# One page step of four moved from a tile's head loop to its begin, in the latent attention of a two-layer decode step

## The chip, the cores and the metric

The kernel runs on one core of a Trainium2 chip. The metric is device time in microseconds (us) of one whole execution; several runs are summed up by their median.

## What is computed

Two trunk layers for 512 prompt rows and 8 samples of 4 new rows: RWKV-7 time mixing and latent attention (8 heads), a PEER mixer, an mLSTM layer, a second PEER mixer. The change lies in the latent attention of the first layer. Prompt rows attend to each other, causally; the samples attend to 4096 past rows each, which lie in a paged cache of 128-row pages (32 pages a sample), and to their own new rows. The part of the reference that matters, for the samples:

```python
def one(args):
    pt, ql, qp, cn, kn = args
    cp = ckv_pool[pt].reshape(-1, KV_LORA)      # 256 wide
    kp = kpe_pool[pt].reshape(-1, QK_ROPE)      # 32 wide
    s_past = (jnp.einsum('qhc,kc->hqk', ql, cp) + jnp.einsum('qhr,kr->hqk', qp, kp)).astype(jnp.float32) * SM_SCALE
    ...
    p = jax.nn.softmax(jnp.concatenate([s_past, s_new], -1), axis=-1).astype(cp.dtype)
    return (jnp.einsum('hqk,kc->qhc', p[..., :n_past], cp)
            + jnp.einsum('hqk,kc->qhc', p[..., n_past:], cn))
```

## The kernel before

`mla_layer` is one stage of the program: its engines start together and the next stage waits for all of them. It goes over five tiles of 128 rows in `ORDER`: first the sample tile (position 0), then the prompt tiles 0 to 3 (positions 1 to 4). Every engine has its own program, written out by hand, and the engines meet at semaphores only.

**A prompt tile t** has a begin and a head loop. In the begin TensorE (PE) turns the normed rows (L1375 to L1381) and the mixed rows of tile t-2 (`out_turn`), makes the queries (L1390), the keys and values of the tile (L1397, L1400), half of the output projection of tile t-2 (`out_part` 0 and 1), turns the queries (L1407) and makes the other half (`out_part` 2 and 3). In the head loop (`i` from 0 to 9) head i gets its scores (L1433), head i-1 its turned probabilities (L1440) and head i-2 its values (L1446), while VectorE (DVE) takes maxima and ScalarE (ACT) exponentials.

**The page steps** are the samples' attention to the cache: two groups of four samples, eight steps a group, each with four pages of each of the four samples; step c (0 to 15) has scores "s" (`scores`, L1299, 12 products), a turn of the exponentials "t" (`turn_probs`, L1311, 4) and values "v" (`values`, L1334, 16). `steps_after(t, i)` says which of them follow iteration i of the head loop of tile t, and all engines take them from this list. Before, four steps stand in each head loop: with scores at i = 1, 3, 5, 7, turns at 2, 4, 6, 8 and values at 3, 5, 7, 9.

**The loads.** The pages of one sample in one step are a unit: four DMAs of keys (144 KB each, L1235, issued by SP) and four of values (128 KB each, L1205, issued by POOL). Both have a ring of six units, so that a step (four units) can be loaded ahead and half of the next one. A unit is loaded when the one six before it has been used: `sp.wait_ge(ps, ...)` and `eng.wait_ge(gv, ...)`. So after the scores of a step the last two key units of the next step are loaded, then the first two of the step behind it; after the values of a step the same happens on the values' ring. The output weights (1 MB a quarter, `load_out`, L1224) come over ACT's queue in two buffers: two quarters for a tile are issued at i = 3 of the tile before, two in the begin, each when `out_part` has freed its buffer. At step 12 SP also loads 1.5 MB of `x` (L1256), ahead of the keys that follow it.

**Banks.** Steps use bank 6 (scores), 7 (turned) and 0 (values). Before, the begin uses these too: bank 0 for the turned queries' input and the tile's values, 6 and 7 for the tile's keys. So no step could be open in the begin, and PE waits there for the last sum of the steps:

```python
pe.wait_ge(s_add, 1 + 4 * t + t // 2)
```

**The start of the stage.** DVE's first instruction waits for the rows of norms and constants (`dve.wait_ge(rows_in, 48)`), then squares the sample rows (`squares`, L1649 on), ACT takes roots (L1498), and DVE norms the rows. ACT issues the load of mixed rows and two quarters of the output weights ahead of all this.

Of the kernel before, what the change touches and what calls it, by code (L numbers as in the profile page):

```python
# [22 lines left out]
P = 128  # L23
# [6 lines left out]
SAMP = TILES - 1  # L30
# [1064 lines left out]
def mla_layer(nc, base, A, proj, mixed_a, x, O):  # L1095
# [5 lines left out]
    JB = NPAGE // JP  # L1101
# [6 lines left out]
    with Stage(nc, "mla") as st:  # L1108
# [65 lines left out]

        def steps_after(t, i):

            if i < 1:
                return []
            c = (t * 8 + i - 1) // 2
            u = lambda c: c // JB * STEPS + c % JB + 1  # L1180
            if i % 2 == 0:
                return [("t", u(c))]
            out = []
            if i > 1:
                out.append(("v", u(c - 1)))
                if c % JB == 0:
                    out.append(("end", c // JB - 1))
                    if c == JB:
                        out += [("s", STEPS), ("t", STEPS), ("v", STEPS)]
            if i < 9:  # L1190
                out.append(("s", u(c)))
            return out
# [33 lines left out]
        with nc.Block() as block:  # L1226
# [53 lines left out]
            def _(pe):  # L1280
# [86 lines left out]
                for pos, t in enumerate(ORDER):  # L1367
                    pe.wait_ge(norm, pos + 1)
                    if pos:
                        pe.wait_ge(ql_kept, 7)  # L1370
                        pe.wait_ge(s_add, 1 + 4 * t + t // 2)
                        if t:
                            pe.wait_ge(tile_ok, t)
                    for i in range(3):
                        turn(bank[:, 0, i * P:(i + 1) * P], cqn[:, i * P:(i + 1) * P], C["ident"])  # L1375
# [9 lines left out]
                    pe.wait_ge(flip_kept, 3 * (pos + 1))  # L1385
                    if pos == 0:
                        pe.wait_ge(wuq_in, 16)
# [4 lines left out]
                    if t < SAMP:  # L1392
                        if t == 0:
                            pe.wait_ge(wkv_in, 32)
                        for h in range(H):
                            for k in range(2):
                                mmul(bank[0:64, 6 + h // 4, h % 4 * P:(h % 4 + 1) * P], wuk[:, k, h * 64:(h + 1) * 64], cT[:, k, :],  # L1397
                                     start=k == 0, stop=k == 1)
                        for k in range(2):
                            mm = mmul(bank[:, 0, :], cT[:, k, :], wuv[:, k, :], start=k == 0, stop=k == 1)  # L1400
                        mm.then_inc(kv, 1)
                    if past >= 0:
                        out_part(past, 0, 1)
                        out_part(past, 1, 1)
                    pe.wait_ge(roped, pos + 1)
# [18 lines left out]
                    pe.wait_ge(kv_kept, 3 * (t + 1))  # L1424
# [37 lines left out]
            def _(act):  # L1462
# [37 lines left out]
                def load_mix(t):  # L1500
                    act.dma_start(mix[:, 0:AW], mixed_a[t * P:(t + 1) * P, :]).then_inc(mix_in, 16)
# [9 lines left out]
                load_mix(0)  # L1511
                for n in range(2):
                    load_out(act, n)
                for pos, t in enumerate(ORDER):
                    if pos == 0:
                        roots(0)
                    past = pos - 2
                    act.wait_ge(flipped, pos + 1)
                    cp(cqT[:, :, :].rearrange("p a b -> p (a b)"), bank[:, 0, 0:3 * P]).then_inc(flip_kept, 1)
                    if t < SAMP:  # L1520
                        cp(cT[:, :, :].rearrange("p a b -> p (a b)"), bank[:, 1, 0:2 * P]).then_inc(flip_kept, 1)
                        if past >= 0:
                            keep_mixed(past, 4)
                        act.wait_ge(kv, t + 1)
                        for i in range(2):
                            cp(KT[0:64, 4 * i:4 * i + 4, t * P:(t + 1) * P], bank[0:64, 6 + i, :].rearrange("p (h x) -> p h x", h=4)).then_inc(kv_kept, 1)
                        cp(Vs[:, t, :], bank[:, 0, :]).then_inc(kv_kept, 1)
                        if past >= 0:
                            for n in (4 * past + 2, 4 * past + 3):
                                load_out(act, n)  # L1530
                    else:
                        cp(knT[:, 0:2, :].rearrange("p a b -> p (a b)"), bank[0:QH, 1, 0:2 * P]).then_inc(flip_kept, 1)
# [49 lines left out]
            def _(dve):  # L1582
# [3 lines left out]
                dve.wait_ge(rows_in, 48)  # L1586
# [87 lines left out]
                def prepare(pos, t):  # L1674
                    for part in range(2):
                        squares(t, part)
                    for part in range(3):
                        norms(pos, t, part)
# [30 lines left out]
                for pos, t in enumerate(ORDER):  # L1709
# [7 lines left out]
                    if past >= 0:  # L1717
                        keep_mixed(past, 5)
                    dve.wait_ge(q_ok, pos + 1)
# [5 lines left out]
                    if t == SAMP:  # L1725
                        dve.wait_ge(ql, 1)
                        V.memset(late[:, :], 0.0).then_inc(pad0, 1)
                        dve.wait_ge(pad0, 1)
                        prepare(1, 0)
                        take([("s", 0), ("t", 0), ("v", 0)])  # L1730
                        continue
                    if past >= 0:
# [1502 lines left out]
```

## Time and profile before

| | |
|---|---|
| median of 3 runs | 4237.89 us (4236.56 to 4241.05) |
| profiled execution | 4231.82 us, of which the span from first to last instruction is 4230.1 us |
| busy share of the span | PE 87%, DVE 59%, POOL 36%, ACT 23% |
| mean granted clock of PE | 0.928 of full speed |
| this stage | from about 579 us to 1061 us of the span |

How to read the rows further below. Rows of the stretches give a stretch of the span, its length, the busy time of PE, PEld (weight loads), DVE, ACT and POOL with instruction counts, the granted PE clock (1 is full speed), the busy share of the 16 DMA engines, and GB/s. Rows of the timeline give start, length, engine, line, operation, the tiles written and read, shape and count (PE counts two passes for a float32 product, so 16 instructions of the kernel are x32), and in brackets how long the engine idled before, and what ended that. Rows of waits give the waiting group, the releaser, the total in us, how often, and the longest. Rows of DMA issues end with the size of one and the median us from issue to landing.

### The profile page before, as it was taken

How to read it: one execution, taken by the hardware profiler on the slowest of the kernel's cores; microseconds unless marked ns; L12 is line 12 of the kernel's file. 1: busy time of each engine (PE TensorE's matmuls, PEld its weight loads, DVE VectorE, ACT ScalarE, POOL GpSimd, SP SyncE). 2: the span in 40 equal slices, each digit the busy share in tenths (PEclk: the TensorE clock that was granted, in tenths of full speed). 3: DMA queues.
4: the chain of work that ended last, by engine and by line, in shares of the span. 5: the costliest groups of instructions: out<-in, count | busy, mean ns of one | idle time of the engine just before them, and what ended most of it. 6: DMA issues, size and time to landing. Idle time of an engine off the chain costs nothing. (4 is left out here: it accounts for less than half of the span.)

```text
span 4230.1 us, 49863 instructions
## 1 busy us (share of the span) xinstructions
PE 3700.6 (87%) x17208; PEld 2783.0 (66%) x17208; DVE 2486.9 (59%) x5436; ACT 991.9 (23%) x2782; POOL 1506.8 (36%) x1332
## 2 busy tenths in 40 slices
PE   9788957677899989889999689958999899899996
PEld 4477844445777767777777445536777677677775
DVE  0155542332598898874555513354897988745556
ACT  0132201122122255430000112211222455410000
POOL 0021213332033566565555200000344656654542
PEclk9898977888999989989999899978999899899998
DMA  3100057786488999999999575414698999999996
GB/s 133 44 14 18 28 162 192 212 227 191 164 315 296 354 398 417 416 396 372 392 400 406 218 264 178 151 52 146 262 343 317 401 416 416 408 380 383 388 406 236
DMA packets 366292, 1154.18 MB, mean 273 GB/s; under 512 B 33602, under 2 KB 157140, under 8 KB 338075
## 3 DMA queue, kind: packets, MB, share of 16 engines
q0 software_dynamic: 159920, 570.80, 35.3%
q1 hardware_dynamic: 180330, 511.00, 33.0%
q10 hardware_dynamic: 25792, 69.21, 4.3%
q8 instruction: 138, 2.26, 0.2%
q14 instruction: 112, 0.91, 0.1%
HBM read 1084.85 MB, written 61.52 MB: 271 GB/s over the span
## 5 line engine op out<-in xcount | busy, mean ns | idle before, releaser
L2079 POOL DMA_INDIRECT peer_ru<-in_u_rows,peer_expert x512 | 777.0, 1518 | 1644.2 <-DVE peer_dot L2395 812.4
L2162 PE MATMUL peer_bank<-peer_xT,peer_u 128*128 128x288 f32 x4096 | 1036.7, 411 | 0.0
L2162 PEld LDWEIGHTS peer_bank<-peer_xT,peer_u 128*128 128x128 f32 x4096 | 778.8, 193 | 207.7 <-issue 0.8
L2395 DVE CUSTOM_DVE_ANT_0 peer_ru<-peer_ru,x 128x1024 f32<-128x1024 f32 x512 | 625.3, 1222 | 468.5 <-PE peer_bank L2217 426.5
L2385 DVE SCALAR_TENSOR_TENSOR y<-peer_rv,peer_weight,y 128x1024 f32<-128x1024 f32 x512 | 657.7, 1285 | 88.5 <-issue 50.3
L2087 POOL DMA_INDIRECT peer_rv<-in_v_rows,peer_expert x512 | 518.8, 1013 | 223.8 <-issue 146.0
L2217 PE MATMUL peer_bank<-peer_u 128*128 128x288 f32 x1408 | 354.3, 414 | 27.5 <-DMA peer_u<-in_v 27.5
L2239 ACT ACTIVATE peer_act_g<-peer_dot 128x1 f32<-128x1 f32 x512 | 103.3, 202 | 1150.9 <-DVE peer_dot L2395 1142.6
L2217 PE MATMUL peer_bank<-region 128*128 128x288 f32 x1408 | 345.0, 406 | 0.0
L2217 PEld LDWEIGHTS peer_bank<-peer_u 128*128 128x128 f32 x1408 | 271.8, 194 | 108.2 <-DMA peer_u<-in_v 32.5
L2217 PEld LDWEIGHTS peer_bank<-region 128*128 128x128 f32 x1408 | 267.5, 190 | 73.9
L2188 PE MATMUL peer_bank<-region 128*128 128x128 f32 x1152 | 174.8, 301 | 81.8 <-DVE region L2489 81.7
L2713 PE MATMUL mlstm_bank<-mlstm_w_in,mlstm_xT 128*128 128x448 f32 (+1 forms) x560 | 223.2, 555 | 21.3 <-DMA mlstm_w_in<-in_w_in_o 21.1
L2188 PEld LDWEIGHTS peer_bank<-region 128*128 128x128 f32 x1152 | 165.3, 212 | 106.0 <-DVE region L2489 75.4
L1205 POOL DMA_DIRECT2D mla_vals<-in_cache_ckv x256 | 140.0, 547 | 260.3 <-issue 253.0
L2713 PEld LDWEIGHTS mlstm_bank<-mlstm_w_in,mlstm_xT 128*128 128x128 f32 x560 | 108.6, 198 | 123.4 <-issue 106.2
L351 PE MATMUL rwkv_bank<-rwkv_solve 128*128 128x512 f32 (+2 forms) x480 | 170.6, 516 | 8.2 <-DMA rwkv_solve<-in_w_in_e 8.2
L2295 ACT ACTIVATE peer_hidden<-peer_bank 128x288 f32<-128x288 f32 x176 | 72.3, 411 | 400.6 <-PE peer_bank L2162 400.6
L2241 ACT ACTIVATE peer_weight<-peer_act_g,peer_gate 128x1 f32<-128x1 f32 x512 | 150.8, 295 | 16.6
L351 PEld LDWEIGHTS rwkv_bank<-rwkv_solve 128*128 128x128 f32 x480 | 88.1, 193 | 89.3 <-issue 76.2
L2124 PE MATMUL peer_bank<-peer_xT,peer_held 128*128 128x288 f32 x512 | 133.1, 414 | 0.0
L2124 PE MATMUL peer_bank<-peer_hidden,peer_held 128*128 128x256 f32 x512 | 119.3, 388 | 11.3 <-DMA peer_held<-in_wq 11.3
(528 smaller groups left out, 4744.6 us busy)
## 6 DMA issues: line engine op xcount, KB each, us to landing
peer_u<-in_uT SPq DMA_DIRECT2D x128, 1024.0 KB, 8.6
peer_u<-in_v SPq DMA_DIRECT2D x32, 2048.0 KB, 13.0
region<-in_v SPq DMA_DIRECT2D x32, 2048.0 KB, 12.2
mlstm_w_in<-in_w_in_o SPq DMA_DIRECT2D x30, 1792.0 KB, 7.3
mla_vals<-in_cache_ckv POOLq DMA_DIRECT2D x256, 128.0 KB, 5.7
peer_held<-in_wq SPq DMA_DIRECT2D x16, 2048.0 KB, 8.8
mla_keys<-in_keysT SPq DMA_DIRECT2D x176, 144.0 KB, 5.2
scratch_early<-peer_hidden ACTq DMA_DIRECT2D x44, 576.0 KB, 9.7
```

Of the source, the lines that this page charges most:

```text
L351: mm = mmul(bank[:, in_bank(i), 0:m], xT[:, k, t * P:(t + 1) * P], w_in_ring[:, n % 2, k, 0:m], start=k == 0, stop=k == KD - 1)
L1205: eng.dma_start(vals[:, n % RING, i, :], A["cache_ckv"][bass.ds(page, 1), :, :].rearrange("a p x -> p (a x)")).then_inc(vin[n % RING], 16)
L2079: pool.indirect_dma_start(ru[:, n % U_ROWS, :], None, u_rows, bass.IndirectOffsetOnAxis(ap=expert[:, T, k:k + 1], axis=0)).then_inc(ru_in[ ...
L2087: pool.indirect_dma_start(rv[:, n % V_ROWS, :], None, v_rows, bass.IndirectOffsetOnAxis(ap=expert[:, T, k:k + 1], axis=0)).then_inc(rv_in[ ...
L2124: mm = mmul(bank[:, c % 2, 0:m], wq[:, i % 2, k, c % 4 * P:(c % 4 + 1) * P], cols[:, k, :], start=k == 0, stop=k == KD - 1)
L2162: mm = mmul(bank[:, UNIT_BANKS[i], 0:TD], u[:, h % URING, i % 2, k, :], xT[:, k, :], start=k == 0, stop=k == KD - 1)
L2188: mm = mmul(bank[:, b % 4, i * NK:(i + 1) * NK], rowhot[:, b % 4, i, :], colhot[:, b % 4, i, :], start=True, stop=True)
L2217: mm = mmul(bank[:, c, 0:TD], v[g % 2][:, j, c * P:(c + 1) * P], part_w, start=g + j == 0, stop=g * GI + j == NK - 1)
L2241: a_(weight[:, n:n + 1], act_g[:, n:n + 1], ACT.Identity, scale=gate[:, T, k:k + 1]).then_inc(weight_ok, 1)
L2385: V.scalar_tensor_tensor(out=y[:, T, :], in0=rv[:, n % V_ROWS, :], scalar=weight[:, n:n + 1], in1=y[:, T, :], op0=ALU.mult, op1=ALU.add).t ...
L2395: V.tensor_tensor_reduce(r, r, x[:, T, :], 1.0, 0.0, ALU.mult, ALU.add, dot[:, n:n + 1]).then_inc(dot_ok, 1)
L2713: mm = mmul(o[:, 0:m], xT[:, k, t * P:(t + 1) * P], w[:, n % 2, k, 0:m], start=k == 0, stop=k == KD - 1)
```

## The change

One step of a tile (step 4t) is taken out of the head loop and stands in the begin: its scores ahead of the queries' product, its turn behind the tile's keys and values, its values behind the first half of the output projection. The other three have scores at i = 1, 4, 7, turns at 2, 5, 8 and values at 4, 7, 9. So that a step may be open in the begin, banks 0, 6 and 7 belong to the steps alone: the begin uses banks 2, 1, 4 and 5, for which it waits for `o_kept` and, earlier than before, for `kv_kept`; the wait for `s_add` goes. At the start of the stage DVE squares the rows before it waits for the norm rows, and ACT's three loads are issued behind its roots.

```diff
+        step = lambda c: c // JB * STEPS + c % JB + 1
+        def steps_before(t, what):
+            return [(what, step(4 * t))]
         def steps_after(t, i):
+            c, at = 4 * t + 1 + (i - 1) // 3, (i - 1) % 3
             if i < 1:
                 return []
-            c = (t * 8 + i - 1) // 2
...
+            if i == 9:
+                out = [("v", step(4 * t + 3))]
+                if (4 * t + 4) % JB == 0:
+                    out.append(("end", t // 2))
+                    if t == 1:
                         out += [("s", STEPS), ("t", STEPS), ("v", STEPS)]
-            if i < 9:
-                out.append(("s", u(c)))
-            return out
+                return out
+            if at == 0:
+                return ([("v", step(c - 1))] if i > 1 else []) + [("s", step(c))]
+            return [("t", step(c))] if at == 1 else []
...
                     if pos:
                         pe.wait_ge(ql_kept, 7)
-                        pe.wait_ge(s_add, 1 + 4 * t + t // 2)
...
-                        turn(bank[:, 0, i * P:(i + 1) * P], cqn[:, i * P:(i + 1) * P], C["ident"])
+                        turn(bank[:, 2, i * P:(i + 1) * P], cqn[:, i * P:(i + 1) * P], C["ident"])
...
                     pe.wait_ge(flip_kept, 3 * (pos + 1))
+                    if t < SAMP:
+                        take(steps_before(t, "s"))
...
+                        if past >= 0:
+                            for i in range(2):
+                                pe.wait_ge(o_kept[i], past + 1)
...
-                            mm = mmul(bank[:, 0, :], cT[:, k, :], wuv[:, k, :], start=k == 0, stop=k == 1)
+                            mm = mmul(bank[:, 1, :], cT[:, k, :], wuv[:, k, :], start=k == 0, stop=k == 1)
                         mm.then_inc(kv, 1)
+                        take(steps_before(t, "t"))
+                        pe.wait_ge(kv_kept, 3 * (t + 1))
                     if past >= 0:
                         out_part(past, 0, 1)
                         out_part(past, 1, 1)
+                    if t < SAMP:
+                        take(steps_before(t, "v"))
                     pe.wait_ge(roped, pos + 1)
...
-                    pe.wait_ge(kv_kept, 3 * (t + 1))
...
-                load_mix(0)
-                for n in range(2):
-                    load_out(act, n)
                 for pos, t in enumerate(ORDER):
                     if pos == 0:
                         roots(0)
+                        load_mix(0)
+                        for n in range(2):
+                            load_out(act, n)
...
-                dve.wait_ge(rows_in, 48)
...
                     for part in range(2):
                         squares(t, part)
+                    if pos == 0:
+                        dve.wait_ge(rows_in, 48)
```

ACT and DVE take their parts of the moved step too: ACT its exponentials ahead of the copies of the tile's keys and its turned copy behind them; DVE its maximum ahead of the queries' copy and its sum behind the rotation.

On PE, the begin of tile 3, from the turned mixed rows to the first heads' scores (L1299 becomes L1302: step scores, here of step 12; L1311 becomes L1314: its turn; L1334 becomes L1337: its values). Before:

```order
L1354 MATMUL mla_bank<-const_base,mla_mix 128x128 x8
L1390 MATMUL mla_bank<-mla_wuq,mla_cqT 128x384 x6
L1397 MATMUL mla_bank<-mla_cT,mla_wuk 64x128 x16
L1400 MATMUL mla_bank<-mla_wuv,mla_cT 128x512 x2
L1364 MATMUL mla_bank<-mla_w_out,mla_mT 128x256 x16
L1407 MATMUL mla_bank<-const_base,mla_q 96x128 x8
L1364 MATMUL mla_bank<-mla_w_out,mla_mT 128x256 x16
L1433 MATMUL mla_bank<-mla_KT,mla_qT 128x512 x2
L1440 MATMUL mla_bank<-const_base,mla_prob 128x128 x4
L1299 MATMUL mla_bank<-mla_keys,mla_qlT 32x512 x12
```

Of the change, the same place:

```order
L1357 MATMUL mla_bank<-const_base,mla_mix 128x128 x8
L1302 MATMUL mla_bank<-mla_keys,mla_qlT 32x512 x12
L1394 MATMUL mla_bank<-mla_wuq,mla_cqT 128x384 x6
L1404 MATMUL mla_bank<-mla_cT,mla_wuk 64x128 x16
L1407 MATMUL mla_bank<-mla_wuv,mla_cT 128x512 x2
L1314 MATMUL mla_bank<-const_base,mla_pp 128x128 x4
L1367 MATMUL mla_bank<-mla_w_out,mla_mT 128x256 x16
L1337 MATMUL mla_bank<-mla_vals,mla_ppT 32x256 x16
L1418 MATMUL mla_bank<-const_base,mla_q 96x128 x8
L1367 MATMUL mla_bank<-mla_w_out,mla_mT 128x256 x16
L1443 MATMUL mla_bank<-mla_KT,mla_qT 128x512 x2
L1450 MATMUL mla_bank<-const_base,mla_prob 128x128 x4
```

All of step 12 now stands ahead of the first head; the scores that follow the first head are step 13's.

On PE, the head loop of tile 3, from the values of step 13 to those of step 14. Before, after i = 5 to after i = 7:

```order
L1334 MATMUL mla_bank<-mla_vals,mla_ppT 32x256 x16
L1299 MATMUL mla_bank<-mla_keys,mla_qlT 32x512 x2
...
L1433 MATMUL mla_bank<-mla_KT,mla_qT 128x512
L1440 MATMUL mla_bank<-const_base,mla_prob 128x128 x4
L1446 MATMUL mla_bank<-mla_Vs,mla_probT 128x64 x4
L1311 MATMUL mla_bank<-const_base,mla_pp 128x128 x4
L1433 MATMUL mla_bank<-mla_KT,mla_qT 128x512
L1440 MATMUL mla_bank<-const_base,mla_prob 128x128 x4
L1446 MATMUL mla_bank<-mla_Vs,mla_probT 128x64 x4
L1334 MATMUL mla_bank<-mla_vals,mla_ppT 32x256 x16
```

Of the change, after i = 4 to after i = 7:

```order
L1337 MATMUL mla_bank<-mla_vals,mla_ppT 32x256 x16
L1302 MATMUL mla_bank<-mla_keys,mla_qlT 32x512 x2
...
L1443 MATMUL mla_bank<-mla_KT,mla_qT 128x512
L1450 MATMUL mla_bank<-const_base,mla_prob 128x128 x4
L1456 MATMUL mla_bank<-mla_Vs,mla_probT 128x64 x4
L1314 MATMUL mla_bank<-const_base,mla_pp 128x128 x4
L1443 MATMUL mla_bank<-mla_KT,mla_qT 128x512
L1450 MATMUL mla_bank<-const_base,mla_prob 128x128 x4
L1456 MATMUL mla_bank<-mla_Vs,mla_probT 128x64 x4
L1443 MATMUL mla_bank<-mla_KT,mla_qT 128x512
L1450 MATMUL mla_bank<-const_base,mla_prob 128x128 x4
L1456 MATMUL mla_bank<-mla_Vs,mla_probT 128x64 x4
L1337 MATMUL mla_bank<-mla_vals,mla_ppT 32x256 x16
```

Three heads stand between the values of two steps where two stood.

## Rows read from the trace of the kernel before

**Rows 1.** Stretches: begin and head loop of tile 1.

```profile
713.90:742.10 28.20, 27.54 (x135) 22.35 (x136) 5.60 (x12) 3.95 (x8) 8.74 (x16) 0.95 0.73 207
742.10:819.80 77.70, 42.99 (x341) 21.27 (x339) 26.36 (x89) 17.02 (x48) 28.41 (x52) 0.76 0.82 228
```

**Rows 2.** Waits of PE in the stage: steps' scores and values for their pages.

```profile
PE mla_bank L1299 <- DMA mla_keys<-in_keysT: 33.7, 8, 14.2
...
PE mla_bank L1334 <- DMA mla_vals<-in_cache_ckv: 26.1, 8, 6.5
...
PE mla_bank L1299 <- DMA x<-in_keysT: 12.7, 3, 7.1
```

**Rows 3.** Timeline of PE: values of steps in tiles 0, 1, 2, 3.

```profile
659.53 3.28 PE L1334 MATMUL mla_bank<-mla_vals,mla_ppT 128*32 128x256 f32 x32
...
675.61 3.64 PE L1334 MATMUL mla_bank<-mla_vals,mla_ppT 128*32 128x256 f32 x32 [5.00 <-DMA mla_vals<-in_cache_ckv]
...
708.65 3.64 PE L1334 MATMUL mla_bank<-mla_vals,mla_ppT 128*32 128x256 f32 x32 [2.18 <-DMA mla_vals<-in_cache_ckv]
...
752.49 1.93 PE L1334 MATMUL mla_bank<-mla_vals,mla_ppT 128*32 128x256 f32 x32
...
808.66 3.64 PE L1334 MATMUL mla_bank<-mla_vals,mla_ppT 128*32 128x256 f32 x32 [4.18 <-DMA mla_vals<-in_cache_ckv]
...
859.40 1.93 PE L1334 MATMUL mla_bank<-mla_vals,mla_ppT 128*32 128x256 f32 x32
...
876.87 3.64 PE L1334 MATMUL mla_bank<-mla_vals,mla_ppT 128*32 128x256 f32 x32 [6.48 <-DMA mla_vals<-in_cache_ckv]
...
915.68 3.21 PE L1334 MATMUL mla_bank<-mla_vals,mla_ppT 128*32 128x256 f32 x32
...
959.47 1.93 PE L1334 MATMUL mla_bank<-mla_vals,mla_ppT 128*32 128x256 f32 x32
...
999.80 1.93 PE L1334 MATMUL mla_bank<-mla_vals,mla_ppT 128*32 128x256 f32 x32
...
1011.48 1.93 PE L1334 MATMUL mla_bank<-mla_vals,mla_ppT 128*32 128x256 f32 x32 [0.56 <-DMA mla_vals<-in_cache_ckv]
```

**Rows 4.** Timeline of PE, tile 1: end of step 5's scores, then step 6's.

```profile
761.31 0.60 PE L1299 MATMUL mla_bank<-x,mla_qlT 96*32 96x512 f32 x2
...
783.23 5.34 PE L1299 MATMUL mla_bank<-mla_keys,mla_qlT 96*32 96x512 f32 x24 [14.22 <-DMA mla_keys<-in_keysT]
```

**Rows 5.** Timeline of PE: two heads' scores (tile 2); a step's scores, turn (tile 3).

```profile
854.01 0.91 PE L1433 MATMUL mla_bank<-mla_KT,mla_qT 96*128 96x384 f32 x2
...
856.84 0.81 PE L1433 MATMUL mla_bank<-mla_KT,mla_qT 96*128 96x384 f32 x2
...
951.70 2.78 PE L1299 MATMUL mla_bank<-mla_keys,mla_qlT 96*32 96x512 f32 x24
...
956.75 0.66 PE L1311 MATMUL mla_bank<-const_base,mla_pp 128*128 128x128 f32 x4
```

**Rows 6.** Timeline, begin of tile 2: output projection's first half; last copy of values.

```profile
832.20 7.07 PE L1364 MATMUL mla_bank<-mla_w_out,mla_mT 128*128 128x256 f32 x32
...
833.36 0.58 ACT L1527 COPY mla_Vs<-mla_bank 128x512 f32<-128x512 f32 x1
```

**Rows 7.** DMA issues: begin of tile 1; loop of tile 1; all output weights.

```profile
mla_w_out<-in_w_out_e ACTq DMA_DIRECT2D x2, 1024.0 KB, 5.0
...
mla_w_out<-in_w_out_e ACTq DMA_DIRECT2D x2, 1024.0 KB, 20.2
...
DMA to landing us min/median/max: 4.9/5.3/27.5
```

**Rows 8.** DMA issues, the stage: 1.5 MB of x ahead of keys.

```profile
x<-in_x SPq DMA_DIRECT2D x1, 1536.0 KB, 10.3
```

**Rows 9.** Timeline, start of the stage: first square, roots.

```profile
588.62 0.56 DVE L1649 TENSOR_TENSOR mla_q<-proj_e 128x384 f32<-128x384 f32 x1 [13.36 <-DMA mla_consts<-in_consts]
...
591.09 0.20 ACT L1498 ACTIVATE mla_ms<-mla_ms 128x2 f32<-128x2 f32 x1 [18.44 <-DVE mla_ms L1655]
```

More of the change, by code:

```diff
@@ L1173, in mla_layer @@
         go, gl, gl_kept, fin = sem("group_normed"), sem("group_latents_turned"), sem("group_latents_kept"), sem("sample_outputs")
+        step = lambda c: c // JB * STEPS + c % JB + 1
+        def steps_before(t, what):
+            return [(what, step(4 * t))]
         def steps_after(t, i):
+            c, at = 4 * t + 1 + (i - 1) // 3, (i - 1) % 3
             if i < 1:
                 return []
-            c = (t * 8 + i - 1) // 2
[L1180 to L1188, printed above, removed]
+            if i == 9:
[3 more added lines that the diff above has]
+                    if t == 1:
                         out += [("s", STEPS), ("t", STEPS), ("v", STEPS)]
-            if i < 9:
-                out.append(("s", u(c)))
-            return out
+                return out
+            if at == 0:
+                return ([("v", step(c - 1))] if i > 1 else []) + [("s", step(c))]
+            return [("t", step(c))] if at == 1 else []
         def four_pages(engine, n):
@@ L1394, in _ @@
                             pe.wait_ge(wkv_in, 32)
+                        if past >= 0:
+                            for i in range(2):
+                                pe.wait_ge(o_kept[i], past + 1)
                         for h in range(H):
                             for k in range(2):
-                                mmul(bank[0:64, 6 + h // 4, h % 4 * P:(h % 4 + 1) * P], wuk[:, k, h * 64:(h + 1) * 64], cT[:, k, :],
+                                mmul(bank[0:64, 4 + h // 4, h % 4 * P:(h % 4 + 1) * P], wuk[:, k, h * 64:(h + 1) * 64], cT[:, k, :],
                                      start=k == 0, stop=k == 1)
                         for k in range(2):
-                            mm = mmul(bank[:, 0, :], cT[:, k, :], wuv[:, k, :], start=k == 0, stop=k == 1)
+                            mm = mmul(bank[:, 1, :], cT[:, k, :], wuv[:, k, :], start=k == 0, stop=k == 1)
                         mm.then_inc(kv, 1)
+                        take(steps_before(t, "t"))
+                        pe.wait_ge(kv_kept, 3 * (t + 1))
                     if past >= 0:
@@ L1516, in _ @@
                         roots(0)
+                        load_mix(0)
+                        for n in range(2):
+                            load_out(act, n)
                     past = pos - 2
                     act.wait_ge(flipped, pos + 1)
-                    cp(cqT[:, :, :].rearrange("p a b -> p (a b)"), bank[:, 0, 0:3 * P]).then_inc(flip_kept, 1)
+                    cp(cqT[:, :, :].rearrange("p a b -> p (a b)"), bank[:, 2, 0:3 * P]).then_inc(flip_kept, 1)
                     if t < SAMP:
@@ L1523, in _ @@
                             keep_mixed(past, 4)
+                        take(steps_before(t, "s"))
                         act.wait_ge(kv, t + 1)
                         for i in range(2):
-                            cp(KT[0:64, 4 * i:4 * i + 4, t * P:(t + 1) * P], bank[0:64, 6 + i, :].rearrange("p (h x) -> p h x", h=4)).then_inc(kv_kept, 1)
-                        cp(Vs[:, t, :], bank[:, 0, :]).then_inc(kv_kept, 1)
+                            cp(KT[0:64, 4 * i:4 * i + 4, t * P:(t + 1) * P], bank[0:64, 4 + i, :].rearrange("p (h x) -> p h x", h=4)).then_inc(kv_kept, 1)
+                        cp(Vs[:, t, :], bank[:, 1, :]).then_inc(kv_kept, 1)
+                        take(steps_before(t, "t"))
                         if past >= 0:
@@ L1718, in _ @@
                         keep_mixed(past, 5)
+                    if t < SAMP:
+                        take(steps_before(t, "s"))
                     dve.wait_ge(q_ok, pos + 1)
@@ L1731, in _ @@
                         continue
+                    take(steps_before(t, "v"))
                     if past >= 0:
```

## The prediction

> **What bounds the kernel now.** I read the busy shares by stretch first, tile by tile, then PE's waits, then PE's timeline around them. The first view shows two unlike halves of a prompt tile [rows 1]: in the begin of tile 1 PE works 27.54 of 28.20 us at a granted clock of 0.95, with DMA busy for 0.73; in the head loop it works 42.99 of 77.70 us at 0.76, and DMA is busy for 0.82. The waits say why [rows 2]: the page steps wait for their pages, for keys 33.7 us and 12.7 us, for values 26.1 us, 72.5 us in these three groups alone. No other engine matters in the loop. So all four steps of a tile, and thus all its page traffic, are asked for in the stretch where the rings of six units are the limit, and in the begin the rings are full and nothing more is asked for.
>
> The timeline tells how a ring sets the pace. From the end of one step's values to the start of the next ones that wait for their load it is 12.80 us in tile 0 (659.53 + 3.28 = 662.81 to 675.61), and 15.54 us in tile 2 (861.33 to 876.87), where output weights are in flight too [rows 3]. The shortest such wait is 9.75 us, at the very end, when hardly anything else is loaded (1001.73 to 1011.48) [rows 3]. The keys' ring can be slower: in tile 1 step 6's scores start 21.3 us after step 5's ended (761.91 to 783.23), 14.22 us of it waiting [rows 4]; there the pair of output weights took 20.2 us to land, against 5.0 us each in the begin [rows 7].
>
> From the end of the first step's values to the start of the fourth's, three such gaps and two value products, it is 45.8 us in tile 0, 54.2 in tile 1, 54.4 in tile 2 and 50.1 in tile 3 (from 662.81, 754.42, 861.33 and 961.40 to 708.65, 808.66, 915.68 and 1011.48) [rows 3].
>
> **The change part by part.** All terms are us on PE's path through the stage; the next stage waits for the end of this one, so they pass to the end undiminished.
>
> *Head loop, gain.* The loop keeps three steps: from its first values (now at i = 4) to the last (i = 9, as before) there are two gaps and one value product. Tile 0 has no output weights in its loop: 2 x 12.80 + 3.64 = 29.2 [rows 3], a gain of 16.6. In tiles 1 to 3 the pair of weights, issued at i = 3, is still landing in the first gap and gone in the second: 15.54 + 12.80 + 1.93 = 30.3 [rows 3], gains of 23.9, 24.1 and 19.8. Together 84.4. PE's own work between two values is no limit: scores 2.78, turn 0.66 [rows 5], three heads at 2.83 (from one head's scores to the next, 854.01 to 856.84, with a step's turn in it) [rows 5], 11.9 in all, below 12.80 though not by much. Bounds: both gaps at 9.75 give 2 x 9.75 + 1.93 = 21.4, at most 27 more in tiles 1 to 3; both at 15.54 give 33.0, 8 less.
>
> *Head loop, cost.* The first step of the loop has its scores at i = 1 and its values at i = 4 instead of 3: one head more ahead of the first values, where nothing hides it. 4 x 2.83 = 11.3. It may be less, since the 2.83 contains a turn of 0.66; with that taken off it is 8.7.
>
> *Begin, cost.* The moved step is work on PE in a stretch that PE fills: scores 2.78, turn 0.66 [rows 5], values 1.93 [rows 3], 5.4. The new early wait for `kv_kept` was covered by 7.07 us of output projection; now only the turn stands ahead of it. ACT's last copy ends at 833.94, 1.7 us after PE went on at 832.20 [rows 6]; less the turn, 1.1 is seen. So 6.5 in tiles 1 to 3. In tile 0 the scores come when PE has just idled: at half clock the products are about 1.4 longer, 7.9. Together 27.4. The exponentials and the maximum lie beside the queries, keys and values; the wait for `o_kept` is met long before, since the queries and the step's scores come first; the removed wait for `s_add` gives nothing, since `tile_ok`, which DVE signals after that sum, is still waited for.
>
> *Begin, what is late next.* Three queues meet the moved step. SP loads keys for the steps ahead from the end of the moved scores on; POOL loads values from the end of its values on; ACT's third quarter of the weights is issued when `out_part` 0 is done. It is needed after `out_part` 1 (half of 7.07 [rows 6]), the step's values (1.93) and the turned queries (about 1), 6.5 us later, and lands in 5.0 us when the queues are quiet [rows 7]. I take 1 us a tile in tiles 1 to 3, 3 in all; bounds 0 and the 20.2 us of the loop [rows 7]. Step 12's last two key units are queued on SP behind 1.5 MB of `x`, which take 10.3 us to land [rows 8], and step 12 now stands in the begin of tile 3; between its predecessor's scores at i = 7 and its own lie a gap of the values and the turned rows, so I take 1, with bounds 0 and 10. The gap ahead of the moved step's values is over 20 us long on PE, so they cost no wait.
>
> *Start.* The squares and roots, from 588.62 to 591.29 [rows 9], go under the wait for the norm rows: 2.7 at least. ACT's 2.25 MB no longer go ahead of the rows, so they land earlier; at most the whole wait of 13.36 us goes [rows 9]. The queries' weights, which are queued behind the rows, must land too. I take 5, near the lower bound.
>
> **The sum:** 84.4 + 5 - 11.3 - 27.4 - 3 - 1 = 46.7. The profiled execution took 4231.8 us, so it would take 4185.1; the median of the runs lies 6.1 above it, and from there it is 4237.9 - 46.7 = 4191.2.
>
> The range of this case: gaps of 33.0 (-8), the start at 2.7 (-2.3), the weights at 4 us a tile (-9) and `x` at 5 (-4) give 4215; gaps of 25 (+16), a head of 2.2 (+2.6), no wait for weights (+3) give 4170.
>
> **The rivals.**
>
> *The weights collide in the begin* (slower). When three queues were busy, weights took 20.2 us to land [rows 7], and the longest of the stage 27.5 [rows 7]. If page traffic that is moved into the begin does that to the third quarter, PE stands for landing less 6.5 us in each of tiles 1 to 3. At 20.2 that is 13.7 a tile, 41 in all, which leaves a gain of 46.7 + 3 - 41 = 9; at 27.5 it is 63 and the time 4251. It decides from a landing of 23 us on. Against it: SP's sixteen issues are done before `out_part` 0 ends, and POOL's begin after the step's values, so that the third quarter falls between them; and only one quarter is in flight where the loop has two. The Trainium skill, in "DMA: Bandwidth & Descriptors", section "Queues, rings and completion order", says that each DMA engine takes its queues in turn, packet by packet; by this rule loads on three queues share alike whatever is needed first, and the sum would have a quarter at about 15 us instead of 5 (an estimate: three times the quiet landing), a cost of 25 instead of 3. The landings of the loop agree with the rule; the begin of before, with one queue and a half busy, does not test it. I give the slower end 0.05.
>
> *The bytes are the bound.* If keys and weights stay in each other's way, the two gaps left become the keys' 21.3 each [rows 4]: 2 x 21.3 + 1.93 = 44.5, gains of 9.7, 9.9 and 5.6 in tiles 1 to 3, 41.8 with tile 0, and a net of 4: 4234, no change. For it: DMA is busy for 0.82 in the loop. Against it: the same pages now have the begin as well, where 0.73 was used [rows 1]. 0.07.
>
> *The moved step's pages are late.* Its last key units are asked for at i = 7 of the tile before. If PE stands 8 us in each begin, 32 of the gain go: 4223. 0.08.
>
> *The rings no longer limit.* With pages loaded through the begin, queues are quieter in the loop, and gaps of 9.75 [rows 3] give 21.4 in tiles 1 to 3: 27 more, 4164. PE's 11.9 between values stands against most of it. 0.13.
>
> **How the numbers follow.** The forecast has 0.67. A measurement of this kernel can tell about 0.2%, 8.5 us, from no change. Faster by more are the forecast, the late pages and the quiet rings, 0.67 + 0.08 + 0.13 = 0.88; within it the bound by bytes, 0.07; slower the colliding weights, 0.05. The predicted time is the forecast's. The range leaves out the three cases above it, 0.20, and takes in nearly all of the quiet rings: 4166 to 4218.
>
> **What would show it.** In the profile of the changed kernel: from the first values in a head loop to the last some 30 us; PE's waits of steps for keys down to a third, those for values not quite halved; the granted clock in the loops higher than 0.76; begins some 35 us long, with DMA busier than 0.73; the third and fourth quarter of the weights landing within 8 us; the first norm at about 586 us of the span. The prediction is wrong if the values' gaps in the loop exceed 16 us, or if PE waits for weights or for the moved step's keys for over 5 us in a begin.

## The result, and the profile after

The changed kernel takes 4210.13 us (median of 4 runs, 4204.34 to 4212.68) against 4238.73 before: a ratio of 0.992 (95% interval 0.9905 to 0.9935). In two more series it was 0.9923 (0.9900 to 0.9947) and 0.9925 (0.9906 to 0.9943), with medians 38 and 33 us apart. It is faster, inside the range, but by 28.6 us where 46.7 were forecast.

One profile against another says it more sharply if the stage alone is measured, from ACT's store of the linear outputs, at the end of the stage ahead, to the last product of the output projection: 486.1 us before (575.29 to 1061.38), 452.7 after (581.57 to 1034.28), 33.4 less (two more profiles of the changed kernel have a stage of 456.3 and 458.7, so 27 to 33 less than the one profile before). The spans differ by 28.4: the stage ahead, in which nothing was edited, ended 6.3 us later in this profile. In the 14 profiles of this study it ended anywhere from 575.0 to 590.5 us, so single spans are not compared below, but stages and gaps.

The stretches of tile 1 after, its begin and its head loop, as in [rows 1]:

```profile
706.15:741.10 34.95, 31.82 (x195) 23.14 (x196) 7.13 (x18) 5.39 (x12) 13.31 (x25) 1.00 1.01 261
741.10:803.06 61.96, 37.66 (x279) 18.80 (x278) 24.93 (x84) 15.69 (x44) 23.94 (x44) 0.75 0.91 242
```

The begin grew from 28.2 to 35.0 us and its DMA share from 0.73 to 1.01; the loop shrank from 77.7 to 62.0, but its granted clock stayed at 0.75. PE's waits after, as in [rows 2]:

```profile
PE mla_bank L1337 <- DMA mla_vals<-in_cache_ckv: 24.3, 4, 8.8
...
PE mla_bank L1450 <- ACT mla_prob L1569: 15.2, 14, 2.9
PE mla_bank L1302 <- DMA mla_keys<-in_keysT: 9.6, 3, 4.7
...
PE mla_bank L1302 <- DMA proj_e<-in_keysT: 4.5, 1, 4.5
...
PE mla_bank L1302 <- DMA x<-in_keysT: 2.8, 1, 2.8
```

Two groups of before that [rows 2] leaves out, keys in a third buffer and the heads' exponentials:

```profile
PE mla_bank L1299 <- DMA proj_e<-in_keysT: 7.8, 1, 7.8
...
PE mla_bank L1440 <- ACT mla_prob L1557: 5.5, 7, 1.2
```

The waits for keys went from 54.2 us in three groups to 16.9. Those for values stayed (26.1, now 24.3 in four waits, one at each tile's end), and the waits for ACT's exponentials grew from 5.5 to 15.2. The loop of tile 1 on PE (values, start of step 6's scores, and the wait for ACT), then the values of tiles 2 and 3, as in [rows 3]:

```profile
753.34 1.93 PE L1337 MATMUL mla_bank<-mla_vals,mla_ppT 128*32 128x256 f32 x32
759.58 5.35 PE L1302 MATMUL mla_bank<-mla_keys,mla_qlT 96*32 96x512 f32 x24 [4.31 <-DMA mla_keys<-in_keysT]
...
771.77 0.44 PE L1450 MATMUL mla_bank<-const_base,mla_prob 128*128 128x128 f32 x2 [2.71 <-ACT mla_prob L1569]
...
775.02 3.64 PE L1337 MATMUL mla_bank<-mla_vals,mla_ppT 128*32 128x256 f32 x32
...
791.94 3.64 PE L1337 MATMUL mla_bank<-mla_vals,mla_ppT 128*32 128x256 f32 x32 [6.62 <-DMA mla_vals<-in_cache_ckv]
...
851.96 1.93 PE L1337 MATMUL mla_bank<-mla_vals,mla_ppT 128*32 128x256 f32 x32
...
876.12 2.88 PE L1337 MATMUL mla_bank<-mla_vals,mla_ppT 128*32 128x256 f32 x32
...
893.93 3.64 PE L1337 MATMUL mla_bank<-mla_vals,mla_ppT 128*32 128x256 f32 x32 [8.81 <-DMA mla_vals<-in_cache_ckv]
...
947.40 1.93 PE L1337 MATMUL mla_bank<-mla_vals,mla_ppT 128*32 128x256 f32 x32
...
969.98 1.93 PE L1337 MATMUL mla_bank<-mla_vals,mla_ppT 128*32 128x256 f32 x32
...
981.85 3.64 PE L1337 MATMUL mla_bank<-mla_vals,mla_ppT 128*32 128x256 f32 x32 [3.51 <-DMA mla_vals<-in_cache_ckv]
```

In what follows the first gap is that from the end of the loop's first values to the next, the second gap that to the last. In tiles 1 to 3 the first gaps are 19.8, 22.2 and 20.7 us (755.27 to 775.02, 853.89 to 876.12, 949.33 to 969.98), and no wait for values ends them; the second are 13.3, 14.9 and 9.9, and waits for values end them. The stretches of the three first gaps:

```profile
755.27:775.02 19.75, 12.73 (x53) 7.03 (x53) 7.22 (x28) 7.11 (x15) 8.84 (x16) 0.67 1.08 293
853.89:876.12 22.23, 15.20 (x62) 8.90 (x61) 7.93 (x29) 8.12 (x18) 8.74 (x16) 0.66 1.08 293
949.33:969.98 20.65, 16.14 (x71) 9.06 (x71) 5.12 (x16) 7.87 (x14) 8.74 (x16) 0.67 1.08 287
```

PE runs at a granted clock of 0.66 to 0.67 there: the step's scores in tile 1 took 5.35 us where they take 2.78 at full clock [rows 5]. The DMA queues while PE waits for the keys in tile 1 (755.27 to 759.58; q10 is ACT's, with the output weights, and q1 SP's, with the keys; packets, MB, share of the 16 engines):

```profile
q10 hardware_dynamic: 1041, 1.05, 85.6%
q1 hardware_dynamic: 221, 0.29, 23.9%
```

### The profile page after: what moved, and what is told of

Same layout as the page of the kernel before. It is cut to its first block and busy times, and to the rows that moved or that the text cites. A ratio compares the mean times of both kernels' runs of the same rounds, so it can differ in the third digit from the quotient of the medians.

```text
span 4201.7 us, 49863 instructions
## 1 busy us (share of the span) xinstructions
PE 3705.8 (88%) x17208; PEld 2789.5 (66%) x17208; DVE 2486.1 (59%) x5436; ACT 991.9 (24%) x2782; POOL 1505.6 (36%) x1332
## 5 line engine op out<-in xcount | busy, mean ns | idle before, releaser
L2095 POOL DMA_INDIRECT peer_ru<-in_u_rows,peer_expert x512 | 768.4, 1501 | 1639.9 <-DVE peer_dot L2411 803.1
L2257 ACT ACTIVATE peer_weight<-peer_act_g,peer_gate 128x1 f32<-128x1 f32 x512 | 150.8, 294 | 16.6
## 6 DMA issues: line engine op xcount, KB each, us to landing
region<-in_v SPq DMA_DIRECT2D x32, 2048.0 KB, 12.2
```

The costliest lines, as they stand in the source:

```text
L2095: pool.indirect_dma_start(ru[:, n % U_ROWS, :], None, u_rows, bass.IndirectOffsetOnAxis(ap=expert[:, T, k:k + 1], axis=0)).then_inc(ru_in[ ...
L2257: a_(weight[:, n:n + 1], act_g[:, n:n + 1], ACT.Identity, scale=gate[:, T, k:k + 1]).then_inc(weight_ok, 1)
```

## The experiments

The theory after the result: the first gap is long since the pair of output weights, issued at i = 3, holds back the keys of the step at i = 4; after that wait PE runs at 1.2 GHz, the lower of its two levels; and ACT's two table loads at i = 4 make PE wait once more. Against it stood: ACT and PE's own order make the gap, whatever the weights do; or the bytes are the bound, wherever they stand.

**e1: the weights of the loop cut to an eighth.**

```diff
+            ks = slice(0, 1) if n % 4 < 2 and 4 <= n < 4 * SAMP - 2 else slice(0, KD)
-            eng.dma_start(w_out[:, n % 2, :, :], w_out_dram[:, :, n % 4 * OC:(n % 4 + 1) * OC]).then_inc(wo_in[n % 2], 16)
+            eng.dma_start(w_out[:, n % 2, ks, :], w_out_dram[:, ks, n % 4 * OC:(n % 4 + 1) * OC]).then_inc(wo_in[n % 2], 16)
```

> The changed kernel, but the pair of output weights that is issued at i = 3 of the loops of tiles 1 to 3 loads only one of its eight blocks (0.125 MB instead of 1 MB each), so tiles 1 to 3 of the output projection reuse stale weights in seven of eight blocks; nothing else moves. Theory: in tiles 1 to 3 the first gap (end of the values at i = 4 to the start of those at i = 7), 19.8, 22.2 and 20.7 us, is made by the weights: they hold back the keys of the step at i = 4 (waits of 4.3, 4.7, 4.5 us), and after that wait PE runs at half clock. Without them the key waits fall under 1.5 us, the granted clock in the loops rises, the first gaps fall to 13 to 15 us and the stage gets 15 to 20 us shorter than in the changed kernel. Rival (ACT's table switches at i = 4 and PE's own order make the gap): first gaps stay above 18 us, stage within 5 us.

The first gaps fell to 13.0, 16.4 and 14.7 us, the key waits at i = 4 to 0, 1.4 and 0.5. Tile 1 of this run on PE (values, scores, the wait for ACT, values, values):

```profile
763.36 3.41 PE L1338 MATMUL mla_bank<-mla_vals,mla_ppT 128*32 128x256 f32 x32
766.64 2.78 PE L1303 MATMUL mla_bank<-mla_keys,mla_qlT 96*32 96x512 f32 x24
...
776.27 0.69 PE L1451 MATMUL mla_bank<-const_base,mla_prob 128*128 128x128 f32 x2 [3.51 <-ACT mla_prob L1570]
...
779.78 3.64 PE L1338 MATMUL mla_bank<-mla_vals,mla_ppT 128*32 128x256 f32 x32
...
798.48 3.64 PE L1338 MATMUL mla_bank<-mla_vals,mla_ppT 128*32 128x256 f32 x32 [9.07 <-DMA mla_vals<-in_cache_ckv]
```

The stretches of its three first gaps:

```profile
766.77:779.78 13.01, 8.50 (x53) 5.53 (x48) 7.48 (x29) 7.21 (x16) 6.66 (x12) 0.75 0.91 245
859.88:876.31 16.43, 11.08 (x61) 7.28 (x61) 7.96 (x29) 8.12 (x18) 8.75 (x16) 0.77 0.95 250
950.24:964.96 14.72, 11.92 (x72) 7.35 (x71) 5.19 (x16) 8.39 (x16) 6.56 (x12) 0.88 0.84 244
```

The scores are at full clock again, PE is busy for 4.1 to 4.2 us less in each gap, and the wait for ACT is still there, so it is a cause of its own. The weights cost 5.8 to 6.8 us in each first gap, most of it as slower work and not as waiting. But the wait for the last values rose from 6.62 to 9.07 in tile 1, and the stage is 444.5, only 8.2 shorter where 15 to 20 were expected: tiles 1 to 3 gained 13.3, and 5 came back in tile 0, where nothing was changed (79.5 against 74.6 us; 76.0 and 81.1 in two more profiles of the changed kernel). That is how far one profile of a tile can be off.

**e2: the same weights issued at i = 0.** One line: `if i == 3 and past >= 0:` before `load_out` on ACT becomes `if i == 0 and past >= 0:`.

> The changed kernel with the loop's pair of output weights issued at i = 0 instead of i = 3, some 8 us earlier, when SP has nothing to load. Theory (weights hold back the keys of the step at i = 4): they have landed by the time, key waits at i = 4 fall from 4.5 us to under 2, first gaps from about 21 us to about 16, the stage is 8 to 15 us shorter. Rival (ACT's table switches and PE's order): no change, within 3 us. Third possibility (bytes are the bound wherever they stand): the key wait stays and the weights only land earlier, within 3 us too.

First gaps 19.2, 18.0, 17.0; key waits at i = 4 of 3.5, 2.9, 1.2; stage 453.7, no shorter, so the expected 8 to 15 us did not come. Tiles 1 to 3 took 275.9 us in sum instead of 280.6. The direction is the theory's, the size is under half of it: alone it does little, since ACT's wait still stands behind the keys (PE's waits for exponentials rose from 15.2 to 19.3).

**e3: the roots at i = 3.** `if i == 4:` before `norm_root` and `roots` on ACT becomes `if i == 3:`.

> The changed kernel with ACT's two roots, and so its two table loads of 1.28 us each, at i = 3 instead of i = 4, behind which no part of a step stands. Theory (keys late by the weights, then half clock): PE's waits of 2.3 to 2.9 us for the exponentials behind the step at i = 4 vanish, but part of it is taken by the values' ring behind; stage 3 to 7 us shorter. Rival (the table switches are what makes the first gap long): stage 10 us or more shorter, first gaps below 17 us.

First gaps 17.8, 17.4, 18.9, and the waits for exponentials fell from 15.2 to 8.4. In tile 0, whose loop has no weights, the first gap fell from 16.0 to 12.2 (15.5 to 16.3 in the other runs with the roots at i = 4, 12.6 to 13.4 in e6, e7 and e11 below, with the roots at i = 3 too). Tiles 1 and 2 took 93.1 and 87.2 us instead of 96.9 and 96.1; tile 3 took 94.0 instead of 87.6, since its begin now waited for step 12's keys:

```profile
896.90 5.19 PE L1302 MATMUL mla_bank<-mla_keys,mla_qlT 96*32 96x512 f32 x24 [7.35 <-DMA mla_keys<-in_keysT]
```

The stage is 448.4, 4.3 shorter. The late keys of the moved step, a rival of the prediction, are real once the tile ahead is shorter; the 1.5 MB of `x` stand ahead of them on SP (e6 moves these). The waits for values are gone in tiles 1 and 2, and keys are waited for at i = 7 instead (2.6 and 4.9 us).

**e4: the start alone, on the kernel before.** The edits at `roots(0)` and `rows_in` of the change, and nothing else of it.

> The kernel before with the start of the stage alone changed: squares ahead of the wait for the norm rows, ACT's loads behind its roots. Theory: from the end of the stage before to the first turn of tile 0 it takes 50 us, as in the changed kernel, instead of 56.4, and the rest of the stage is as before: stage 6 us shorter than before. Rival (the gain of the start comes from the step in the begin, or is given back by later loads): under 3 us.

From the end of the stage ahead to the first turn of tile 0: 53.8 us, 2.6 less than before; the changed kernel shows 50.0, 53.0 and 51.7 in its three profiles. The stage is 477.4, but 5.0 of its 8.7 lie behind the last tile, where nothing was edited. So the expected 50 us and 6 us were missed, and 2.6 is within the rival's "under 3". In the 13 profiles with this start it took 50.0 to 53.8 us against 56.4 in the one without: it is worth 2.6 to 6.4 us, and one profile of before tells no more.

**e5 to e8: three moves on the changed kernel, timed beside it.** e6 has the roots at i = 3 and `x` loaded behind the two key units (`n == LATE + 2` becomes `n == LATE + 4`); e7 the weights at i = 0 too; e8 moves the loop's steps as well, with roots at i = 2:

```diff
-            c, at = 4 * t + 1 + (i - 1) // 3, (i - 1) % 3
-            if i < 1:
-                return []
+            c, at = 4 * t + 1 + i // 3, i % 3
...
-                return ([("v", step(c - 1))] if i > 1 else []) + [("s", step(c))]
+                return ([("v", step(c - 1))] if i else []) + [("s", step(c))]
```

e5:

> The changed kernel itself, once more and beside the next three. Both theories: 28 to 40 us faster than before; the stage at 450 to 456 us; first gaps (values at i = 4 to values at i = 7) of tiles 1 to 3 at 19 to 23 us. How far the single parts of the stage differ from the first trace tells what one look can't tell.

e6:

> The changed kernel with the roots at i = 3, and with SP's load of 1.5 MB of x behind the two key units that step 12 still needs, instead of ahead of them. Theory (first gap = key wait by the weights, then half clock, then the table switches): the switches were worth 2 to 5 us a tile, and what the roots at i = 3 alone gave back in tile 3 (a wait of 7.4 us for step 12's keys) goes; 10 to 15 us below the changed kernel. Rival (the values' ring is the bound behind it and takes all of it): within 4 us of the changed kernel.

e7:

> The one before with the pair of weights at i = 0 too. Theory: keys of the step at i = 4 wait less than 3 us in tiles 1 to 3, first gaps 14 to 17 us; 4 to 8 us below the one before. Rival (bytes only move from one gap to another): within 3 us of it.

e8:

> Scores of the loop's three steps at i = 0, 3, 6 instead of 1, 4, 7, values at 3, 6, 9, so that three heads stand in each gap; roots at i = 2, weights at i = 0, x as in the two kernels before. Theory: the last gap (13 to 15 us of which 3.5 to 8.8 us are waited) takes one head more under its wait, and the loop's first values come one head sooner: 2 to 3 us a tile, 8 to 12 in all below the one before, value waits at the end of the tiles under 4 us each. Rival (first gap, set by keys, grows by as much, as SP has less time for it): within 4 us.

| | median us | ratio to before (95%) | stage us | first gaps, tiles 1 to 3 | second gaps |
|---|---|---|---|---|---|
| e5, the change | 4208.97 | 0.9923 (0.9900 to 0.9947) | 456.3 | 18.9, 22.3, 19.8 | 12.5, 14.7, 9.8 |
| e6 | 4208.76 | 0.9927 (0.9890 to 0.9964) | 455.1 | 17.5, 17.3, 20.0 | 10.8, 13.7, 9.8 |
| e7 | 4200.86 | 0.9902 (0.9874 to 0.9930) | 448.1 | 12.3, 16.7, 15.0 | 15.3, 11.6, 9.9 |
| e8 | 4203.39 | 0.9907 (0.9872 to 0.9942) | 448.9 | 16.0, 15.8, 17.2 | 15.1, 15.3, 15.4 |

e5 repeats the first and second gaps of the change within 1 us, so those are no accident. e6 missed: no faster than the change. Its begin of tile 3 still waited for keys, for 2.3 us instead of 7.4, but was as long as in e3 (42.2 against 42.3 us): the third quarter of the weights landed later (8.5 us instead of 6.0) and was waited for, for 2.2 us, and the output projection around that wait took 8.86 us instead of 7.07. The first gaps are close to e3's, and keys waited 2.7 and 4.8 at i = 7 in tiles 1 and 2. So the rival's "within 4 us" came true, but by keys and weights and not by the values' ring, for which PE did not wait in tiles 1 and 2. With the weights moved too (e7) the first gaps are where e1 had them, and the median is 8 us lower, at the upper end of what was expected, though the intervals overlap. One key wait at i = 4 (3.5 us in tile 2) is above the 3 expected. e8 did to the waits for values at the tiles' ends what was expected (none above 1 us), but in tiles 1 to 3 keys were waited for 2.2 to 4.7 us at each of the loop's later two steps instead, and it is no faster than e7, as its rival had it.

**e9: e8 with the loop's weights at an eighth.** The edit of e1 on e8.

> The kernel with steps at i = 0, 3, 6 (roots at i = 2, x later, weights at i = 0), with the loop's pair of weights cut to an eighth in tiles 1 to 3, so that output is made with stale weights in seven of eight blocks. Theory (once the order is even, the DMA engines' time is the bound): 5.5 MB less at the 290 GB/s of the first gaps are 19 us, and the sum of PE's waits for keys and values in tiles 1 to 3 falls by at least 12 us, the stage to some 432 us from 449. Rival (the rings' latency is the bound, a load after a release, whatever else is in flight): key waits of 2 to 4 us a step stay, stage 441 us or more.

The stage is 436.9, between the two expectations. The waits decide: PE's waits for keys in tiles 1 to 3 are gone (24.0 us in e8, six waits), but five waits for values came in their place, 20.2 us in sum, as in tile 1:

```profile
766.32 3.64 PE L1336 MATMUL mla_bank<-mla_vals,mla_ppT 128*32 128x256 f32 x32 [3.41 <-DMA mla_vals<-in_cache_ckv]
...
784.17 3.64 PE L1336 MATMUL mla_bank<-mla_vals,mla_ppT 128*32 128x256 f32 x32 [4.53 <-DMA mla_vals<-in_cache_ckv]
```

In sum that is 4 us less waiting with 5.5 MB fewer to load, not 12; the stage is 12.0 shorter, 8.0 of it in tiles 1 to 3. The gaps in tiles 1 to 3 are 12.3 to 14.2 us but for the very last (10.3), near the 12.8 of the values' ring in tile 0 before [rows 3].

What the ring's time is made of can be read from POOL. In tile 1 the values end at 754.06, and the next ones need two units, eight loads. The issue of the eighth, its landing, and the landing of four loads at a quiet time of this run (issued from 740.7 on):

```profile
761.53 0.56 POOL L1206 DMA_DIRECT2D mla_vals<-in_cache_ckv  x1 [0.16 <-issue]
...
mla_vals<-in_cache_ckv POOLq DMA_DIRECT2D x1, 128.0 KB, 4.7
...
mla_vals<-in_cache_ckv POOLq DMA_DIRECT2D x4, 128.0 KB, 2.4
```

So 7.5 us of the 12.26 pass from the release to the last issue, and 4.7 to its landing, of which traffic makes up about 2.3. In the second gap of tile 1 the eighth load is issued 7.6 us after the values and lands in 6.5; at the very end of the kernel before, with the gap of 9.75, it was 7.3 and 2.3. By this reading the larger part of the ring's time is release and issue and not transfer, and traffic costs 2 to 4 us a gap. A deeper ring of values wasn't tried, so that this is the reading of the waits and landings and no test of the ring itself.

**e10 to e12: the change, e7 and e8 with more rounds.**

e10:

> The changed kernel for comparison on the same chip with the next two. Both theories: 0.990 to 0.994 of the time before; stage 450 to 457 us.

e11:

> Roots at i = 3, x later, weights at i = 0, again and with more rounds. Theory: the three moves are worth 5 to 10 us together, since the DMA engines take the rest back: 0.987 to 0.991 of the time before, stage 445 to 450 us. Rival (what is saved in the first gap is all given back at the end of the tiles): same as the changed kernel within 3 us.

e12:

> Steps at i = 0, 3, 6 with the other moves, again and with more rounds. Theory (DMA time is the bound): no better than the one before within 4 us, its waits being for keys where the other's are for values. Rival (the values' ring at the end of the tile was the bound): 6 us or more below it.

| | median us | ratio to before (95%) | stage us |
|---|---|---|---|
| e10, the change | 4208.93 | 0.9925 (0.9906 to 0.9943) | 458.7 |
| e11, as e7 | 4201.03 | 0.9900 (0.9880 to 0.9921) | 441.6 |
| e12, as e8 | 4195.74 | 0.9889 (0.9869 to 0.9910) | 441.8 |

Both were again below the change, by 8 and 13 us, after 8 and 6 in the first series; the intervals of each series still touch or overlap the change's, but with the shorter stages of all four profiles (441.6 to 448.9 against 452.7, 456.3 and 458.7) and the same sign in both series they beat the change, and clearly the kernel before. The first gaps of tiles 1 to 3 were 16.6, 21.2 and 19.9 us in e10 and 14.8, 16.0 and 14.7 in e11, so that three profiles of the change (16.6 to 19.8, 21.2 to 22.3 and 19.8 to 20.7) and three with the weights cut or moved with the roots (e1, e7 and e11: 12.3 to 14.8, 16.0 to 16.7 and 14.7 to 15.0) do not meet in any tile. Of the stages expected, that of e10 came out longer (458.7 against 450 to 457) and that of e11 shorter (441.6 against 445 to 450). The 5 us between e11 and e12 lie between the expectations, and no difference is shown: equal stages, overlapping intervals. PE's waits of e12 for keys and the exponentials of heads:

```profile
PE mla_bank L1300 <- DMA mla_keys<-in_keysT: 16.4, 5, 4.5
...
PE mla_bank L1448 <- ACT mla_prob L1567: 10.4, 12, 1.5
PE mla_bank L1300 <- DMA x<-in_keysT: 5.2, 2, 2.9
PE mla_bank L1300 <- DMA proj_e<-in_keysT: 4.7, 1, 4.7
```

## Why the prediction was right in direction and too large in size

By its own terms, from the profiles before and after:

| term | predicted | measured |
|---|---|---|
| loop, first values to last, tiles 0 to 3 | 16.6, 23.9, 24.1, 19.8 | 14.7, 17.6, 14.3, 17.6 |
| one head more ahead of the first values | -11.3 | -7.4 |
| begins, with the waits for weights and `x` | -31.4 | -27.0 |
| start of the stage | 5 | 6.4 |
| value products' clock, end of the stage | not in the sum | -2.8 |
| sum | 46.7 | 33.4 |

*Right: the begin.* From the first turn to the first head's scores it grew by 6.8, 6.6, 7.1 and 6.5 us in tiles 0 to 3; the forecast was 7.9 and three times 6.5. PE saw 1.20 us of the earlier wait for `kv_kept` (1.1 forecast) and 1.49 us for the third quarter of the weights. The third and fourth quarter landed in 7.5 us (the median of the two) where 8 was the limit set. In tile 1:

```profile
722.34 7.17 PE L1367 MATMUL mla_bank<-mla_w_out,mla_mT 128*128 128x256 f32 x32 [1.20 <-ACT mla_Vs L1538]
...
733.88 7.17 PE L1367 MATMUL mla_bank<-mla_w_out,mla_mT 128*128 128x256 f32 x32 [1.49 <-DMA mla_w_out<-in_w_out_e]
```

So the colliding weights, the rival with the other sign, did not happen in the begin. By the rule of the Trainium skill that was weighed there ("DMA: Bandwidth & Descriptors", "Queues, rings and completion order") a quarter would have taken about 15 us (the estimate for three full queues). The trace shows 7.5, with fewer than three queues busy: from 726.10 to 733.84, while the third quarter landed, POOL's queue moved nothing, ACT's took 66.7% of the engines' time and SP's 43.2%.

*Right: the start.* The norm rows landed 6.2 us after SP's first issue (585.69 to 591.88, against 579.42 to 588.62 before), with the squares under the wait. The gain of 6.4 us against the 5 forecast is that of this profile; e5 and e10, with the same kernel, show 3.4 and 4.7:

```profile
585.73 0.56 DVE L1660 TENSOR_TENSOR mla_q<-proj_e 128x384 f32<-128x384 f32 x1 [4.20 <-PEq L143]
...
591.88 0.17 DVE L1672 RECIPROCAL mla_ms<-mla_ms 128x2 f32<-128x2 f32 x1 [3.72 <-DMA mla_consts<-in_consts]
```

*Wrong: the first gap.* The step that failed is "PE's own work between two values is no limit: ... 11.9 in all, below 12.80 though not by much". With it went the 15.54 for the first gap of tiles 1 to 3, which came out at 19.8, 22.2 and 20.7; these 16.0 us are most of the 20.2 by which the loop's term was too large. The gap was taken from the values' ring, as if PE's path were ready when the values land. It isn't. Three things stand in a row on PE there: the keys of the step at i = 4, late by 4.3 to 4.7 us; then PE's own work, which took 12.7, 15.2 and 16.1 us at a granted clock of 0.66 to 0.67 (a mean of its two levels, 1.2 and 2.4 GHz); and one more wait of 2.3 to 2.7 us in tiles 1 and 2 for ACT, which since the move has the step's exponentials and both table loads behind one another at i = 4:

```profile
767.13 1.28 ACT L1500 ACT_TABLE_LOAD   x1
...
768.74 1.28 ACT L1569 ACT_TABLE_LOAD   x1
```

e1 showed the first of them to be the weights' doing and the second to follow from it (without the weights gaps of 13.0 to 16.4 us, work of 8.5, 11.1 and 11.9 us, scores in 2.78 us), e3 and e7 the third. So 11.9 was a fair size for the work after a short wait or none; what failed is that PE would not wait for keys ahead of it and would keep its clock. e7 and e11 load the same bytes as the change and have first gaps like e1's, so in the first gap it is the place of the weights that costs, not their bytes alone. In tile 0, without weights, the first gap of 16.0 instead of 12.80 holds a wait for ACT of 2.9 us, which e3 removed. The prediction had the weights in the right gap, but priced them on the values alone, and left the 14.22 us of key wait in [rows 4] to a rival. It also named the sign by which it would be wrong, gaps of values above 16 us.

*Wrong: the values' waits.* They were to be not quite halved and stayed. The second gaps are the ring's: 11.5 us in tile 0, 13.3, 14.9 and 9.9 in the others, near the 12.80 assumed. But each now ends in a wait, since only two heads stand in it, and PE is hardly held up by keys there (0.6 us in tile 1). In e9 such waits are what is left when the waits for keys are gone.

*The other signs.* The waits for keys fell to 16.9 of 54.2 us, about a third, and the begin of tile 1 is 35.0 us long, both as forecast. From the first values of a loop to the last it took 31 to 40 us instead of some 30, and the granted clock in tile 1's loop did not rise (0.76 and 0.75). And the begin of before was not a stretch in which nothing is loaded: sixteen loads of values were issued in its first half, and DMA was busy for 0.73 at 207 GB/s over the whole of it [rows 1].

*Of the other rivals:* the bound by bytes was wrong as put (the net gain is not 4, and e9 with 5.5 MB less still waits for 20 us), though the begin's DMA share of 1.01 and the first gaps' 1.08 show little room, and traffic still lengthens the landings in e9. Late pages of the moved step: none in the changed kernel, 7.35 us in e3. Quiet rings: not seen; only the last second gap of the stage, 9.9, is near 9.75, as it was before.

## What to carry to other kernels

Spreading a loaded step into a stretch that the loads leave partly idle pays what the head loop's waits say only if each gap is costed on every path that must be ready at its end: values, keys, and the engine's own work at the clock that it will have after a wait. When steps are moved, look again at what else is issued at the iteration where they now stand: a pair of loads at i = 3 cost some 6 us a tile in the new order, and two table loads at i = 4, where heads waited for their exponentials for 1.2 us at most in the old one, 2 to 4 us in tiles 0 to 2. Whether the loads were harmless in the old order was not tested; the key wait of 14.22 us behind them [rows 4] speaks against it. After each wait that is removed, the next ring shows; stop when the waits only change their name.

## What the runs showed of the hardware that was not expected

A wait of 4.3 us is followed by work at half clock that costs nearly as much again: 5.35 us for scores that take 2.78 in e1, and PE busy for 4.2 us more over the whole gap (12.73 against 8.50). The granted clock was 0.89 over the wait, so it fell before the wait ended, and 0.50 over the scores. A ring's pace is mostly not the transfer: of 12.3 us from the end of the values to the next ones in e9, 7.5 pass until the last of eight loads of 128 KB is issued, and that load lands in 4.7, or in 2.4 when it is quiet. And the time of a stage that no edit touches differs by up to 15.5 us between profiles (575.0 to 590.5 us to its end), so that two spans alone, 28.4 us apart here, could have put the change anywhere from 13 to 44 us.
